# Hybrid DeltaNet and attention block: the scale section of the first modulation in two column parts

**Profiler page.** The page is one execution under the profiler, slowest core; times in us unless marked ns, Lnnn a source line. Parts: engine busy times, 40 slices in busy tenths (PEclk is TensorE's granted clock), DMA queues, the critical chain, the costliest instruction groups (busy, mean ns, idle before and its releaser), DMA issues.

```text
span 1306.3 us, 16429 instructions; the slowest of 8 cores (1279.4 to 1306.3 us)
## 1 busy us (share of the span) xinstructions
PE 1120.6 (86%) x6486; PEld 973.8 (75%) x6486; DVE 984.0 (75%) x1152; ACT 711.7 (54%) x1035; POOL 176.2 (13%) x190
## 2 busy tenths in 40 slices
PE   0521999999999996898898898899998899999998
PEld 0321779999999985787787786777876677777776
DVE  3579567897788667765776757775977888889887
ACT  0300846554344457355455445456756677777775
POOL 0000000232111111520431520520000000000000
PEclk9955899999799987787799989997999899999999
DMA  9999495787678779354255253266999699999995
GB/s 289 334 323 337 141 322 168 244 291 262 211 235 269 258 228 315 119 193 166 97 187 172 97 194 129 100 255 206 336 346 366 222 338 348 331 347 346 329 348 208
DMA packets 48220, 326.80 MB, mean 250 GB/s; under 512 B 5632, under 2 KB 6656, under 8 KB 10640
## 3 DMA queue, kind: packets, MB, share of 16 engines
q1 hardware_dynamic: 43248, 307.11, 68.5%
q0 software_dynamic: 4896, 18.65, 4.6%
HBM read 320.50 MB, written 5.24 MB: 249 GB/s over the span
## 4 chain that ended last, share of the span: by engine, by line
PE 62%; DVE 17%; DMA 11%; ACT 7%; issue 4%; SPq 0%; DVEq 0%; ACTq 0%; POOLq 0%
PE bank L1346 16%; PE bank L1348 15%; PE bank L1347 15%; DMA raw<-in_adastream_dram 6%; DVE w_lo L919 6%; DMA raw<-in_wstream_dram 4%; ACT w_hi L511 4%; PE bank L1627 3%; PE bank L1621 3%; DVE ada_acc L897 3%; PE bank L1377 2%; PE bank L1605 1%; ACT scaled L538 1%; DVE amat L1159 1%; ACT act_hi L540 1%
## 5 line engine op out<-in xcount | busy, mean ns | idle before, releaser
L919 DVE TENSOR_TENSOR w_lo<-raw,w_hi 128x1024 fp32r<-128x1024 f32 x284 | 343.9, 1245 | 88.0 <-ACT w_hi L511 85.0
L511 ACT ACTIVATE w_hi<-raw 128x1024 fp32r<-128x1024 f32 x284 | 290.9, 1056 | 144.6 <-DMA raw<-in_wstream_dram 92.0
L1346 PE MATMUL bank<-w_hi,h_hi 128*128 128x512 f32 x416 | 184.0, 442 | 21.4 <-DVE w_lo L919 17.6
L1346 PE MATMUL bank<-act_hi,w_hi 128*128 128x264 f32 (+1 forms) x640 | 186.5, 291 | 0.0
L1348 PE MATMUL bank<-act_lo,w_hi 128*128 128x264 f32 (+1 forms) x640 | 183.2, 286 | 0.0
L1347 PE MATMUL bank<-act_hi,w_lo 128*128 128x264 f32 (+1 forms) x640 | 182.9, 286 | 0.0
L897 DVE SCALAR_TENSOR_TENSOR ada_acc<-raw,csilu,ada_acc 128x2048 f32<-128x2048 f32 x63 | 148.0, 2349 | 31.5 <-DMA raw<-in_adastream_dram 30.4
L1347 PE MATMUL bank<-w_hi,h_lo 128*128 128x512 f32 x416 | 171.6, 413 | 0.0
L1348 PE MATMUL bank<-w_lo,h_hi 128*128 128x512 f32 x416 | 171.5, 412 | 0.0
L491 POOL TENSOR_TENSOR a_lvl<-amat,joins 128x384 f32<-128x384 f32 (+1 forms) x72 | 106.3, 1491 | 168.2 <-DVE amat L1159 94.2
L1347 PEld LDWEIGHTS bank<-act_hi,w_lo 128*128 128x128 f32 x640 | 124.1, 194 | 0.9
(11 more groups left out here) (296 smaller groups left out, 2067.7 us busy)
## 6 DMA issues: line engine op xcount, KB each, us to landing
raw<-in_wstream_dram SPq DMA_DIRECT2D x128, 1024.0 KB, 9.3
raw<-in_adastream_dram SPq DMA_DIRECT2D x80, 1024.0 KB, 9.0
raw_acc<-in_wstream_dram SPq DMA_DIRECT2D x22, 1024.0 KB, 15.0
raw_late<-in_wstream_dram SPq DMA_DIRECT2D x22, 1024.0 KB, 16.2
raw<-in_mostream_dram SPq DMA_DIRECT2D x14, 1024.0 KB, 12.6
raw_acc<-in_mostream_dram SPq DMA_DIRECT2D x10, 1024.0 KB, 13.8
raw<-in_adalast_dram SPq DMA_DIRECT2D x8, 1024.0 KB, 5.4
raw_late<-in_mostream_dram SPq DMA_DIRECT2D x8, 1024.0 KB, 12.1
```

The lines of the kernel that those rows point to most:

```text
L511: act.activation(w_hi[q % 4][:, :], raw[buffer(pos)][:, half * PIECE:(half + 1) * PIECE], ACT.Copy).then_inc(hi_done, 1)
L919: dve.tensor_tensor(w_lo[q % 4][:, :], raw[buffer(POS_W[w])][:, half * PIECE:(half + 1) * PIECE], w_hi[q % 4][:, :].bitcast(FP32), ALU.sub ...
L1346: pe.matmul(out, a_hi, b_hi, start=first, stop=False)
```

**Old kernel.**

| what | us |
|---|---|
| median of 3 runs (1302.24 to 1304.69) | 1303.75 |
| the profiled execution | 1308.08 |
| its span (slowest core, 3) | 1306.3 |
| TensorE busy | 1120.6 |
| VectorE busy | 984.0 |
| ScalarE busy | 711.7 |

**Task.**

```python
mod = jnp.dot(jax.nn.silu(c), w_ada) + b_ada                 # 2048 -> 6 x 2048
shift1, scale1, gate1, shift2, scale2, gate2 = jnp.split(mod[:, None, :], 6, axis=-1)
h = rms_norm(x, norm1_w) * (1.0 + scale1) + shift1           # 512 x 2048
proj = jnp.dot(h, w_in)
...                                                          # DeltaNet and window attention branches
x = x + gate1 * jnp.dot(merged, w_out)
h = rms_norm(x, norm2_w) * (1.0 + scale2) + shift2
u = jnp.square(jax.nn.relu(jnp.dot(h, w_mlp_in)))
x = x + gate2 * jnp.dot(u, w_mlp_out)
```

**Modification.** The scale section is read as 16 slots of only the first 1536 columns (12 blocks). The last 512 columns of all 16 slots come as four further slots of 1 MB ("rest"), placed in the stream around weight slots 0 and 1. VectorE sums them up in 16 instructions of 512 columns between the lows of the blocks; TensorE sums the first 12 blocks, starts the projection, and sums the last four behind block 9; ScalarE waits for their gain ahead of block 12. ScalarE's splits of weight slots 1 and 2 and VectorE's splits of slots 1 and 2 get other places.

```diff
+SCALE_FIRST, SCALE_REST = 12, 4
...
-    plan = [("ada", n) for n in range(2 * KT)] + [("w", 0), ("w", 1)]
+    plan = [("ada", n) for n in range(2 * KT)] + [("w", 0), ("rest", 0), ("w", 1), ("rest", 1), ("rest", 2), ("rest", 3)]
...
                 if before == "w":
                     sp.wait_ge(lo_done, 2 * j + 2)
+                elif before == "rest":
+                    sp.wait_ge(rest_step, KT // SCALE_REST * (j + 1))
...
+            elif kind == "rest":
+                src = adastream[KT + 4 * i:KT + 4 * i + 4][:, :, P * SCALE_FIRST:].rearrange("a p n -> p a n")
+                dst = dst.rearrange("p (a n) -> p a n", a=4)
+            elif KT <= i < 2 * KT:
+                src, dst = adastream[i][:, 0:P * SCALE_FIRST], raw[buffer(n)][:, 0:P * SCALE_FIRST]
...
         split_hi(0)
-        split_hi(1)
 
         act.wait_ge(gain_done, 1)
         act.wait_ge(x_scaled, KT)
         for k in range(KT):
+            if k == SCALE_FIRST:
+                act.wait_ge(gain_rest, 1)
             if k >= 4:
                 act.wait_ge(lo_made, k - 3)
...
-            if k == 11:
+            if k == 3:
+                split_hi(1)
+            elif k == 9:
                 split_hi(2)
...
+            at = slice(0, P * SCALE_FIRST if section == 1 else SLOT)
             if m == 0:
-                dve.tensor_scalar(acc[:, :], src[:, :], csilu[:, 0:1], None, ALU.mult).then_inc(ada_step, 1)
+                dve.tensor_scalar(acc[:, at], src[:, at], csilu[:, 0:1], None, ALU.mult).then_inc(ada_step, 1)
             else:
                 dve.wait_ge(ada_step, i)
-                dve.scalar_tensor_tensor(out=acc[:, :], in0=src[:, :], scalar=csilu[:, m:m + 1], in1=acc[:, :], op0=ALU.mult, op1=ALU.add).then_inc(ada_step, 1)
+                dve.scalar_tensor_tensor(out=acc[:, at], in0=src[:, at], scalar=csilu[:, m:m + 1], in1=acc[:, at], op0=ALU.mult, op1=ALU.add).then_inc(ada_step, 1)
+
+        def scale_rest(i):
+
+            pos = next(n for n, what in enumerate(PLAN) if what == ("rest", i))
+            dve.wait_ge(raw_full[buffer(pos)], landed(pos))
+            acc = ada_acc[1][:, P * SCALE_FIRST:]
+            for t in range(4):
+                k = 4 * i + t
+                src = raw[buffer(pos)][:, 512 * t:512 * (t + 1)]
+                if k == 0:
+                    dve.tensor_scalar(acc, src, csilu[:, 0:1], None, ALU.mult).then_inc(rest_step, 1)
+                else:
+                    dve.wait_ge(rest_step, k)
+                    dve.scalar_tensor_tensor(out=acc, in0=src, scalar=csilu[:, k:k + 1], in1=acc, op0=ALU.mult, op1=ALU.add).then_inc(rest_step, 1)
...
-        ada_finish(1)
-
-
-        dve.wait_ge(mod_done, 2)
-        dve.scalar_tensor_tensor(out=gain[:, 0, :], in0=mod[:, SC1:SC1 + KT], scalar=1.0, in1=par[:, N1W:N1W + KT], op0=ALU.add, op1=ALU.mult).then_inc(gain_done, 1)
+
+        def scale_gain(k0, k1, summed, count, done):
+
+            dve.wait_ge(summed, count)
+            at = slice(SC1 + k0, SC1 + k1)
+            made, n = (mod_first, 1) if k0 == 0 else (mod_done, 2)
+            dve.tensor_tensor(mod[:, at], bank[7][:, at], par[:, BADA + SC1 + k0:BADA + SC1 + k1], ALU.add).then_inc(made, 1)
+            dve.wait_ge(made, n)
+            dve.scalar_tensor_tensor(out=gain[:, 0, k0:k1], in0=mod[:, at], scalar=1.0, in1=par[:, N1W + k0:N1W + k1], op0=ALU.add, op1=ALU.mult).then_inc(done, 1)
+
+        scale_gain(0, SCALE_FIRST, scale_summed, 1, gain_done)
         for k in range(KT):
-            if k in (3, 12):
-                stream_to(1 + k // 12)
+            if k == 5:
+                stream_to(1)
+            elif k in (7, 9, 11):
+                scale_rest(k // 2 - 2)
+                cursor[0] += 1
+            elif k == SCALE_FIRST:
+                stream_to(2)
+                scale_gain(SCALE_FIRST, KT, ada_summed, 2, gain_rest)
             dve.wait_ge(hi_made, k + 1)
...
-        ada_sum(1)
-
+        pe.wait_ge(ada_step, 2 * KT)
+        pe.wait_ge(mod_done, 1)
+
+        def scale_sums(k0, k1):
+
+            for j in range(k0, k1):
+                last = pe.matmul(bank[7][:, SC1 + j:SC1 + j + 1], part(ada_acc[1], j), ones[:, 0:1], start=True, stop=True)
+            return last
+
+        scale_sums(0, SCALE_FIRST).then_inc(scale_summed, 1)
...
+                if 4 * j + k == 9:
+                    pe.wait_ge(rest_step, KT)
+                    scale_sums(SCALE_FIRST, KT).then_inc(ada_summed, 1)
```

More of the change, by code:

```diff
@@ L291, in hybrid_block_kernel @@
     hi_done, lo_done, piece_used, ada_step, ada_summed, mod_done = (sem(n) for n in ("hi_done", "lo_done", "piece_used", "ada_step", "ada_summed", "mod_done"))
+    rest_step, scale_summed, mod_first, gain_rest = (sem(n) for n in ("rest_step", "scale_summed", "mod_first", "gain_rest"))
     c_silu, ones_set, sq_done, sq_used, ln_done, rstd_done, x_scaled, gain_done, scaled_done, hi_made, lo_made = (
@@ L402, in _ @@
                     sp.wait_ge(lo_done, 2 * j + 2)
+                elif before == "rest":
+                    sp.wait_ge(rest_step, KT // SCALE_REST * (j + 1))
                 else:
                     sp.wait_ge(ada_step, j + 1)
+            dst = raw[buffer(n)][:, :]
             if kind == "w":
                 src = w_source(i)
+            elif kind == "rest":
[3 more added lines that the diff above has]
+                src, dst = adastream[i][:, 0:P * SCALE_FIRST], raw[buffer(n)][:, 0:P * SCALE_FIRST]
             elif i < 5 * KT:
@@ L410, in _ @@
                 src = adalast[i - 5 * KT]
-            sp.dma_start(raw[buffer(n)][:, :], src).then_inc(raw_full[buffer(n)], 16)
+            sp.dma_start(dst, src).then_inc(raw_full[buffer(n)], 16)
         for b in range(2):
@@ L926, in stream_to @@
                     ada(i)
+                elif kind == "rest":
+                    scale_rest(i)
                 else:
```

**Estimate beforehand.** VectorE and one serial chain, not the reads, were taken to set the pace where the change acts. 12.4 us gained against 16.3 lost left 3.9, taken as 3.5 us: 1307.3 us, range 1300.5 to 1313.

**Effect.** Change in run time: +0.85%.

| | median us | ratio to before, 95% interval |
|---|---|---|
| before | 1303.51 (4 runs) | |
| changed | 1314.68 (4 runs, 1313.81 to 1315.27) | 1.0085 [1.0068, 1.0103] |

The change costs 11 us. The slowest core is another one than before (5 instead of 3), so the traces are compared over all cores: the mean of the eight spans goes from 1289.5 to 1304.1 us, 14.6 more. In the trace of before, cores 2 and 3 had a clock of 0.921 and 0.915, the others 0.933 to 0.942; over the other six cores the mean goes from 1285.3 to 1304.9 us, 19.6 more.

A forecast was written before the change was run, and what follows sets the result against it.

The forecast's parts named there:

- 12.4 us gained ahead of the first block: Up to block 0's scaling: shorter accumulations and fewer sums bring the first scaled block to 121.6 us, from 134.01.
- 16.3 us lost behind it: From block 0 to slot 4: slot 4 ready about 54.4 us after the first scaled block instead of 38.
- 10.7 us for the shorter accumulations: Scale section: a quarter of each accumulation removed, 0.58 us on 15 tiles and the last, 8.7 to 10.7 us.
- four sums fewer ahead of the first block: TensorE's sums before block 0: 4 of 16 removed from ahead of it, 1.75 us.
- the first half of slot 2's lows is ready about 29 us after the first block: VectorE behind block 0: block lows, slot 1's split, rests and starting waits put it at about 29, formerly 19.1.
- TensorE stands for 7 us ahead of block 8: TensorE reaches block 8 about 22 us after block 0 and waits 7 us for slot 2's first half.
- waits at the start: VectorE from block 0: an unsized last term in the count to slot 2's first half at about 29 us.
- the late sums come near 34 us: Sums of the last four blocks come only behind block 9, near 34 us counted from block 0.
- TensorE stands again for 4 us ahead of block 12: Blocks 12 to 15 (5.6 us), then slot 3's split at 43, make TensorE stand 4 us before block 12.
- three modulation tiles still follow: Ahead of slot 4: the small projection and three modulation tiles still follow, slot 4 ready at about 54.4 us.
- TensorE sets the time after slot 4: After slot 4 TensorE sets the time, so the 3.9 us mostly stay; 3.5 us taken.
- the forecast 3.9 us: Net loss at slot 4: 16.3 us lost against 12.4 gained, of which 3.5 us was taken for the kernel.

The follow-up runs named there:

- the second trace: The changed kernel run again with no edit, on another chip, against the kernel before on that chip: ratio 1.0131 [1.0063, 1.0199].

**Why the prediction was wrong.**

It said 1307.3 us, a loss of 3.5 us, from 12.4 us gained ahead of the first block and 16.3 us lost behind it. The time went up by 11.2 us (1303.51 to 1314.68, ratio 1.0085 [1.0068, 1.0103]). The direction was right, and so was the chain behind the first block as far as VectorE's work goes. What failed is the gain ahead of the first block, which was priced too high and took the reads as no limit, and two terms of the loss that stood at nothing: the late read of weight slot 2, and TensorE's lower clock behind a stand.

**Main cause of the measured outcome.** The work that the change puts behind the first block delays the later weight slots by far more than the head, the stretch ahead of that block, gets shorter. Weight slot 4, behind which TensorE is busy, is ready 14.8 us later than before (mean of the cores): the gain for the first blocks comes 5.2 us earlier, and slot 4 comes 56.9 instead of 36.9 us after it. The 20.0 us fall into parts. With the last quarter's columns neither read nor accumulated and all sums ahead, slot 4 came 38.9 us after the gain: 2.0 us, as long as ScalarE's split of slot 1, which the change moves among the blocks. With the last four blocks' sums put behind block 9 it came 46.7 us after the gain: 7.8 us. With the four slots of the last quarter also read, but only 8 of every 512 columns accumulated, 52.9; with them accumulated but not read, 55.3; with both, 56.9: a further 10.2 us.

**That the head gets 12.4 us shorter, since VectorE and not the reads sets the pace of the scale section, was wrong.** The gain came 5.2 us earlier. The missing 7.2 us have three parts, all as means of the cores:

- 2.7 us of price. The prediction counted 10.7 us for the shorter accumulations, the upper end of its 8.7 to 10.7; its own 0.58 us for 16 tiles are 9.3. Measured, the accumulations follow each other at 2.35 us instead of 2.88, which is 0.53 us on each of 14 intervals and on the last one, 8.0 us.
- 2.1 us of reads. VectorE waited 2.7 us for them in the scale section instead of 0.7, and from the first accumulation behind the shift section's sums to the last it took 3.1 us more than 14 times its own pace, where before that was 1.0.
- 2.4 us that are no effect of the change: the section started that much later in the changed kernel's first trace, at 84.5 instead of 82.0 us, and not in the second trace (82.1), where the gain came 9.1 us earlier.

That VectorE set the pace before was true as far as its waits show, but the reads were only just behind, and the prediction gave them no term. With the accumulations cut to 1536 columns and the tiles still read whole, the last accumulation started at 123.3 us, as before (123.4); with the tiles read short too, at 117.4. The interval of 2.88 us hid this, as it stood where VectorE worked on tiles that had landed while it stood still for the sums of the shift section. That the head got shorter at all hangs on both cuts.

The DMA engines moved fewer bytes for the same busy share on short tiles. The windows of core 0 with short tiles, no last quarter and all sums ahead (stretch, its length, busy time and instructions of TensorE, weight loads, VectorE, ScalarE and GpSimd, clock, DMA share, GB/s):

```profile
74.00:84.00 10.00, 6.99 (x32) 6.90 (x32) 3.87 (x5) 0.00 (x0) 0.00 (x0) 0.50 0.92 296
84.00:120.00 36.00, 0.00 (x0) 0.00 (x0) 32.81 (x29) 0.00 (x0) 0.00 (x0) 0.50 0.90 262
```

and of the same kernel with the tiles read whole:

```profile
74.00:84.00 10.00, 6.99 (x32) 6.90 (x32) 3.87 (x5) 0.00 (x0) 0.00 (x0) 0.50 1.01 347
84.00:120.00 36.00, 0.00 (x0) 0.00 (x0) 30.05 (x26) 0.00 (x0) 0.00 (x0) 0.50 0.97 316
```

262 GB/s at a share of 0.90 is 291 for a full one; 316 at 0.97 is 326. The share itself is lower too; that four buffers with 768 KB each hold less ahead may be why, but no run shows it. The Trainium skill, "DMA: Bandwidth & Descriptors", section "Measured (HBM→SBUF, 128 partitions, SWDGE, issued from GpSimd)", advises transfers of at least 1 MiB for 75% of peak. The trace agrees in direction, 768 KB tiles moving about a tenth less for each busy share than 1 MB ones; here the reads are issued by SyncE, and whether the size or the cut rows (6 KB of 8 KB) does it was not separated.

**That four sums fewer ahead of the first block are worth 1.75 us was right**: the first sums took 5.29 instead of 7.00 us.

**That the first half of slot 2's lows is ready about 29 us after the first block (they start at 28), and that TensorE stands for 7 us ahead of block 8, was right for VectorE's work alone and left out the read.** With the last quarter accumulated but not read, the lows started 28.5 us after the gain and TensorE stood for 7.06 us. In that agreement is some luck: the terms that the prediction lists before its "waits at the start" add up to 21.3 us, and it priced an accumulation of 512 columns at 0.65 us where they follow each other at 0.78 (four in 3.11). With the reads too, in the changed kernel, the lows started at 30.2 us (before, 18.3), and the stand was 8.8 us on the mean of the cores and 10.19 on the slowest. The prediction has no term for slot 2's read. On core 5 of the changed kernel it was asked for at 144.45 us, when slot 1's split had freed its buffer, and landed 8.70 us later; ScalarE stood 6.59 us for it, and blocks 10 and 11 stood behind its split. With the accumulations cut to 8 columns the effect was still there (slot 2 at 26.4 us, 21.7 without the reads).

**That the late sums come near 34 us, 6 us behind the start of slot 2's lows, missed the clock.** On the slowest core they came 7.8 us behind that start. TensorE had stood for 10 us and came back at the lower of its two levels, 1.2 GHz; the windows of the changed kernel:

```profile
156.00:162.00 6.00, 0.00 (x0) 0.00 (x0) 5.29 (x7) 1.93 (x3) 0.00 (x0) 0.56 0.52 175
162.00:166.00 4.00, 3.76 (x9) 3.02 (x10) 1.23 (x2) 0.00 (x0) 0.00 (x0) 0.50 0.79 283
166.00:170.00 4.00, 4.00 (x20) 3.37 (x20) 0.31 (x2) 0.00 (x0) 0.00 (x0) 0.88 0.71 223
170.00:174.00 4.00, 3.88 (x17) 2.82 (x15) 1.44 (x3) 3.85 (x6) 0.00 (x0) 1.00 0.00 0
174.00:178.00 4.00, 0.00 (x0) 0.00 (x0) 2.69 (x4) 3.61 (x5) 0.95 (x2) 0.90 0.00 0
178.00:182.00 4.00, 3.90 (x9) 3.14 (x10) 1.12 (x2) 0.63 (x1) 0.65 (x2) 0.50 0.85 203
```

The products after the stand follow at 0.43 us instead of 0.23, the first ten of them, so about 2 us, on the chain to the second gain, the one for the last four blocks. It came 8.5 us behind the start of slot 2's lows (mean of the cores). In the kernel with the late sums but nothing of the last quarter read or accumulated, where the stand ahead of block 8 was 1.63 us on core 5, the product after it took 0.47 us and not 0.76, and the second gain came 6.6 us after slot 2's start. The Trainium skill, "TensorE: Matmul & The Clock Gate", section "What's actually happening", has an idle array at 1.2 GHz and a busy one at 2.4; the trace agrees, 0.50 behind the stand and 1.00 in the stretch from 170 to 174 us.

**That TensorE stands again for 4 us ahead of block 12, and that three modulation tiles still follow, was right**: the stand is 4.20 to 4.23 us on every core of all five traces with late sums, and 11.1 us lie between slot 3's lows and slot 4's, before and after.

**That TensorE sets the time after slot 4, so that the loss mostly stays, was right**: 14.8 us at slot 4, and 14.6 us in the mean span.

Summed up, the head was taken 7.2 us too large (12.4 against 5.2) and the loss behind it 3.7 us too small (16.3 against 20.0): together 10.9 us, the whole distance between the forecast 3.9 us and the 14.8 us at slot 4. The 3.7 us are about what the read of slot 2 (1.7 us, 30.2 against 28.5) and the clock (about 2 us) make. Why the median of the slowest core moved by 11.2 us and not by 14.8 stays open; the low clock of the slowest core of the profiled run before (0.915) may have a part in it.

**What to carry to other kernels.**

An interval between two instructions of a stream tells the consumer's own pace while a stock of landed tiles lasts; what the stream can deliver shows only once that is used up. Before work is cut from the engine that sets the pace, look how far behind the next limit lies: here it was about 1 us. Work that moves from ahead of a pipeline into it is paid in the order of each engine: here 16 small accumulations and four buffers' worth of reads fell in front of the next weight slot, and late sums made a chain of their own through TensorE, VectorE and ScalarE. Where a sum has a long stand of TensorE in it, the slower products behind the stand belong into the sum too: here ten of them, about 2 us behind a stand of 10.19 us.

**What the runs showed of the hardware.**

An accumulation of 8 columns still takes VectorE about 0.25 us from start to start (four in 1.01 us), one of 512 columns 0.78 us and one of 2048 2.4 us, so a part of a quarter the width costs a third.

Behind the same stand of 4.21 us the clock fell at different points. In the kernel with the late sums but nothing of the last quarter read or accumulated, the first product after it still took 0.47 to 0.49 us on three cores, and on core 5, one of these, the third and the next ones took 0.63; the stretch of 4 us that held them had a mean granted clock of 0.64. On the other five cores of that kernel the first product took 0.76 or 0.77 us, as on every core of the changed kernel, where the stretch from 178 to 182 us on core 5 had 0.50. A stand of 1.63 us on core 5 left the clock at 1.00. So a stand of about 4 us was followed by slower products in each of these cases, and every kernel here with late sums has one.
